# Another order of the model dimension in the expert stage of a hybrid attention and mixture-of-experts layer

**Profiler page.** How to read it: one execution, slowest core, us unless ns; L and a number is a source line. 1 busy time by engine, 2 the same in 40 slices (tenths; PEclk the granted TensorE clock), 3 DMA queues, 4 the chain that set the end, 5 groups by cost and what they waited for, 6 DMA issues and landing times.

```text
span 1161.8 us, 22586 instructions
## 1 busy us (share of the span) xinstructions
PE 992.9 (85%) x9034; PEld 638.3 (55%) x9039; DVE 399.6 (34%) x941; ACT 250.7 (22%) x502; POOL 215.4 (19%) x319
## 2 busy tenths in 40 slices
PE   5999999998989989899999994982887878977892
PEld 4445764456745757677677752432554545555561
DVE  3100838967858656101000002436211112212221
ACT  5011232116755345200000001111111111111110
POOL 1000210201000000030000020003333434444452
PEclk9999999999989999999999997995899999999996
DMA  9642645336000266950300045028699898698734
GB/s 352 226 155 102 233 149 210 120 110 211 1 1 1 74 215 222 320 150 1 121 25 0 1 189 211 34 105 324 265 402 404 328 365 318 209 398 322 258 51 127
DMA packets 70752, 212.35 MB, mean 183 GB/s; under 512 B 10429, under 2 KB 24941, under 8 KB 64210
## 3 DMA queue, kind: packets, MB, share of 16 engines
q1 hardware_dynamic: 55488, 181.77, 41.4%
q0 software_dynamic: 14880, 28.88, 9.7%
q10 hardware_dynamic: 306, 0.56, 0.1%
HBM read 195.21 MB, written 18.08 MB: 184 GB/s over the span
## 4 chain that ended last, share of the span: by engine, by line
PE 59%; DMA 21%; DVE 8%; issue 5%; ACT 4%; POOL 1%; SPq 1%; POOLq 0%; DVEq 0%; ACTq 0%
PE ps L2116 12%; PE ps L1769 10%; DMA mem<-h_rows,mem 9%; DMA expert_rows<-mem 7%; PE ps L2127 6%; PE ps L2222 5%; PE ps L2171 4%; PE ps L1797 3%; PE ps L1816 3%; PE ps L2233 3%; DMA mem<-in_x_sample 2%; PE ps L1712 2%; PE ps L1730 2%; DMA mem<-in_w_in 2%; PE ps L1898 1%
## 5 line engine op out<-in xcount | busy, mean ns | idle before, releaser
L2222 PE MATMUL ps<-mem 128*32 128x256 f32 x3072 | 178.8, 384 | 18.5 <-DVE mem L1650 11.6
L2222 PEld LDWEIGHTS ps<-mem 128*32 128x32 f32 x3072 | 117.5, 111 | 76.1 <-issue 34.5
L2116 PE MATMUL ps<-mem 128*128 128x320 f32 x512 | 139.2, 432 | 1.1 <-DVEq L1427 1.1
L2233 PE MATMUL ps<-mem 128*32 128x256 f32 x1536 | 96.4, 391 | 40.9 <-DVE mem L1643 32.0
L2116 PEld LDWEIGHTS ps<-mem 128*128 128x128 f32 x512 | 97.2, 190 | 41.7 <-issue 1.3
L1769 PE MATMUL ps<-mem 128*128 128x512 f32 (+1 forms) x320 | 113.3, 514 | 1.8 <-ACT mem L969 0.9
L2233 PEld LDWEIGHTS ps<-mem 128*32 128x32 f32 x1536 | 57.7, 112 | 73.8 <-issue 54.2
L1769 PEld LDWEIGHTS ps<-mem 128*128 128x128 f32 x320 | 54.1, 190 | 58.6 <-issue 58.6
L781 POOL TENSOR_TENSOR mem<-mem 128x320 f32<-128x320 f32 x16 | 13.8, 861 | 387.3 <-DVEq L1468 387.3
L826 POOL DMA_INDIRECT expert_rows<-mem x48 | 76.5, 1593 | 42.4 <-POOL mem L824 36.8
L1465 DVE TENSOR_TENSOR mem<-mem,ps 128x320 f32<-128x320 f32 x32 | 15.7, 490 | 192.7 <-PE ps L2127 192.7
(11 more groups left out here) (303 smaller groups left out, 1200.2 us busy)
## 6 DMA issues: line engine op xcount, KB each, us to landing
mem<-in_w_exp_gate SPq DMA_DIRECT2D x16, 2048.0 KB
mem<-in_w_exp_up SPq DMA_DIRECT2D x16, 2048.0 KB, 15.0
mem<-in_w_exp_down SPq DMA_DIRECT2D x16, 2048.0 KB, 14.9
mem<-in_w_ada SPq DMA_DIRECT2D x12, 2048.0 KB, 14.7
mem<-in_w_in SPq DMA_DIRECT2D x9, 2048.0 KB, 14.3
mem<-in_cache_b_k SPq DMA_DIRECT2D x8, 1024.0 KB, 5.5
mem<-in_cache_b_v SPq DMA_DIRECT2D x8, 1024.0 KB, 9.0
mem<-in_w_out SPq DMA_DIRECT2D x2, 2048.0 KB, 11.1
```

Source lines behind the costliest of these rows:

```text
L2116: last = mm(b[:, 0:320], w[:, k, P * (m % 4):P * (m % 4) + P], hT[:, k, 320 * h:320 * h + 320], start=(k == 0), stop=(k == KD - 1))
L2222: last = mm(z[UNIT * q:UNIT * q + UNIT], hxT[:, UNIT * k:UNIT * k + UNIT], w[:, :, 512 * k + P * q:512 * k + P * q + P], start=(k == 0), s ...
L2233: last = mm(bank(2, QRT)[UNIT * q:UNIT * q + UNIT], hidT[:, UNIT * k:UNIT * k + UNIT], mw_down[n % 3][:, k, QRT * q:QRT * q + QRT], start= ...
```

**Timings so far.**

- median of 3 runs: 1163.64 us (1160.83 to 1163.85)
- profiled execution: its time: 1163.85 us
- profiled execution: span of its trace: 1161.8 us
- TensorE busy in matmuls: 992.9 us, 85%
- VectorE, ScalarE, GpSimd busy: 34%, 22%, 19%
- SyncE's DMA queue (q1): 55488 packets, 181.77 MB
- GpSimd's DMA queue (q0): 14880 packets, 28.88 MB
- chain that ended last: TensorE, DMA: 59%, 21%
- of it by line: gathers, scatters: 9%, 7%

**Reference program.**

```python
h = rms_norm(x, p["norm2_g"]) * (1 + sc2) + sh2
x = x + g2 * grouped_moe(h, p["w_router"], p["b_router"], p["w_exp_gate"], p["w_exp_up"], p["w_exp_down"])

def grouped_moe(h, w_router, b_router, w_gate, w_up, w_down):   # D_MODEL 1024, D_EXPERT 512, N_EXPERTS 16, TOP_K 2
    hf = h.reshape(b * t, d)                                    # 640 tokens
    affinity = jax.nn.softmax((hf @ w_router).astype(jnp.float32), axis=-1)
    ...                                                         # best group, its top two experts, gates (640, 16)
    for e in range(N_EXPERTS):
        hidden = jax.nn.silu(hf @ w_gate[e]) * (hf @ w_up[e])
        y = y + gates[:, e:e + 1] * (hidden @ w_down[e])
    return y.reshape(b, t, d)
```

**Change tried.** An element d of the 1024 lay in partition and block so that each partition held eight neighbouring rows of the gate or up weights (16 KB in one run); now block k holds rows 128k to 128k + 127, one row (2 KB) for each partition. The 512 rows of the down weights lay four to a partition (16 KB in one run); now partition 32q + j holds in block b row 128q + 32b + j (runs of 4 KB), and they are fetched in four transfers of 32 partitions each. The h2 rows are written in the matching order (block, quarter, j in place of quarter, j, block), the product of gate and up is written as it lies, without a reordering view, and the router's weights and the turned blocks of h2 follow.

```diff
--- before.py
+++ after.py
@@ -279,7 +279,7 @@
         sg = [[view(O_TMP + 7168 + 640 * i + 320 * j, 320) for j in range(2)] for i in range(2)]
         gb = [[view(O_TMP + 8448 + 640 * i + 320 * j, 320) for j in range(2)] for i in range(2)]
         h2 = [view(O_TMP + 7168 + 1024 * i, 1024) for i in range(2)]
-        by_row = [x.rearrange("p (q k j) -> p q j k", q=4, j=UNIT) for x in h2]
+        by_block = [x.rearrange("p (q b j) -> p b q j", q=4, j=UNIT) for x in h2]
         wr = view(O_OB, 256, "p (k n) -> p k n", k=KD)
         sq_junk = view(O_OB + 256, 1024)
         lgs = [view(O_OB + 1280 + P * i, P) for i in range(2)]
@@ -677,8 +677,13 @@
             def expert_part(n, w):
 
                 k, e = 3 * (n % 3) + w, expert_of(n)
-                src = a[("w_exp_gate", "w_exp_up", "w_exp_down")[w]][0, e]
-                sp.dma_start(mw[k], src.rearrange("(p k) n -> p (k n)", p=P)).then_inc(w_ld[k], 16)
+                if w == 2:
+                    src = a["w_exp_down"][0, e].rearrange("(q b j) n -> q j b n", q=4, j=UNIT)
+                    for q in range(4):
+                        sp.dma_start(mw_down[n % 3][UNIT * q:UNIT * q + UNIT], src[q]).then_inc(w_ld[k], 16)
+                else:
+                    src = a[("w_exp_gate", "w_exp_up")[w]][0, e].rearrange("(k p) n -> p k n", p=P)
+                    sp.dma_start(mw[k].rearrange("p (k n) -> p k n", k=KD), src).then_inc(w_ld[k], 16)
 
             def hold(sm, val):
                 sp.wait_ge(sm, val)
@@ -786,10 +791,10 @@
             pool.dma_start(brb, a["b_router"].unsqueeze(0).broadcast_to([P, NE])).then_inc(brb_ld, 16)
             own(g.memset(wr, 0.0))
             own.settle()
-            by_rows = a["w_router"].rearrange("(q j h b) n -> h b j q n", q=4, j=UNIT, h=2)
+            by_rows = a["w_router"].rearrange("(h b q j) n -> h b j q n", h=2, b=4, q=4)
             for h in range(2):
                 for b in range(4):
-                    pool.dma_start(wr[UNIT * b:UNIT * b + UNIT, h:KD:2, 0:NE], by_rows[h, b]).then_inc(wr_ld, 16)
+                    pool.dma_start(wr[UNIT * b:UNIT * b + UNIT, 4 * h:4 * h + 4, 0:NE], by_rows[h, b]).then_inc(wr_ld, 16)
             for t in range(NT):
                 pool.wait_ge(h2_ready, 2 * t + 2)
                 pool.dma_start(h2d[P * t:P * t + P, :], h2[t % 2]).then_inc(h2_st[t % 2], 16)
@@ -1489,15 +1494,15 @@
                 if t >= 2:
                     result(dve, ("h2T", t - 2, 1))
                     dve.wait_ge(h2_st[t % 2], 16 * (t // 2))
-                def rows(x):
-                    return x.rearrange("p (q j k) -> p q j k", j=UNIT, k=KD)
+                def blocks(x):
+                    return x.rearrange("p (b q j) -> p b q j", q=4, j=UNIT)
 
                 for n in range(2):
-                    dst = by_row[t % 2][:, 2 * n:2 * n + 2]
+                    dst = by_block[t % 2][:, 4 * n:4 * n + 4]
                     c = slice(512 * n, 512 * n + 512)
                     step(v.scalar_tensor_tensor(gated[n], x1[:, t, c], rstd2[:, t:t + 1], m[:, 1024 + 512 * n:1536 + 512 * n],
                                                 ALU.mult, ALU.mult))
-                    v.tensor_tensor(dst, rows(gated[n]), rows(m[:, c]), ALU.add).then_inc(h2_ready, 1)
+                    v.tensor_tensor(dst, blocks(gated[n]), blocks(m[:, c]), ALU.add).then_inc(h2_ready, 1)
 
             def logit_rows(t):
                 r = result(dve, ("lg", t))
@@ -1647,8 +1652,7 @@
                 hold(sil_done, u + 1)
                 if u.__class__ is not int or u:
                     hold(hidT_ready, u)
-                v.tensor_tensor(hid.rearrange("p (k j) -> p j k", k=4), sil.rearrange("p (j k) -> p j k", k=4),
-                                bank(1)[:, 128:256].rearrange("p (j k) -> p j k", k=4), ALU.mult).then_inc(hid_done, 1)
+                v.tensor_tensor(hid, sil, bank(1)[:, 128:256], ALU.mult).then_inc(hid_done, 1)
 
             def turn_hid(u):
 
@@ -2147,7 +2151,7 @@
                 for h in range(2):
                     pe.wait_ge(h2_ready, 2 * t + h + 1)
                     b = may_fill(("h2T", t, h))
-                    filled(("h2T", t, h), turn4(b, [h2[t % 2][:, P * k:P * k + P] for k in range(4 * h, 4 * h + 4)]))
+                    filled(("h2T", t, h), turn4(b, [h2[t % 2][:, P * (2 * q + h):P * (2 * q + h) + P] for q in range(4)]))
 
             def part_logits(t):
                 pe.wait_ge(h2T_ready, t + 1)
@@ -2251,7 +2255,7 @@
                     hold(hxT_ready, u + 1)
                     hold(hid_done, u)
                     gate_up(n, u)
-                    pe.wait_ge(w_ld[3 * (n % 3) + 2], 16 * (n // 3 + 1))
+                    pe.wait_ge(w_ld[3 * (n % 3) + 2], 64 * (n // 3 + 1))
                     down(n, u - 1)
             down(NE - 1, at + units - 1)
```

**Predicted.** Small transfers sharing DMA engines with weights were taken to set two stretches, the loop then bounded by TensorE (249 us) and DMA (251 us): 1163.6 - 14 (x1) - 30 (loop) - 1 (additions, product) = 1119 us, range 1096 to 1145 us.

**Outcome.** The kernel now needs 3.8% more time.

The changed kernel takes 1206.04 us (median of 4 runs, 1200.07 to 1214.89) where the kernel before takes 1162.24 us: 1.0385 times as long, with a 95% interval of 1.0314 to 1.0458. It is slower by about 4%.

What follows compares the result with a forecast made beforehand.

Steps and rivals of the forecast that it cites:

- x1, the residual input, would land 14 us earlier: Before the expert loop: x1 (2.6 MB), issued behind 8.4 MB of weights, lands in 10 to 13 us, not 26.78; 14 saved.
- queues take turns by packet: DMA queues sharing the 16 engines: the larger packet takes the larger share, so x1's 4 KB rows lose to 16 KB runs.
- Gathers and scatters would land in under 5 us: Expert loop: with short weight runs small transfers land in under 5 us; a 128 KB gather had taken 13.10 us.
- the loop would meet the DMA's floor: Expert loop: TensorE runs at its pace until it meets the weights; floors 249 us by TensorE, 251 us by DMA.
- 326 less 30: Expert loop: 276 us possible against 326; 30 of the 50 us taken, as large and small experts idle either side.
- the loop's floor is 96.8 MB at 386 GB/s: Expert loop: all its bytes move at the rate of 2 KB rows, a DMA floor of 251 us.
- strongest way to the other side: Bandwidth-bound loop: gathers gain nothing, down weights onto 32 partitions move at half rate; 1185 us, chance of slower 0.08.
- half of the loss would be hidden: In the slower case, 27 MB of down weights at 193 GB/s add 70 us, of which perhaps 35 aren't hidden.
- The additions and the product, about 1 us: Contiguous additions (1.03 us each, four on the chain) and the product of gate and up together give about 1 us.

**Why the prediction was wrong.**

The kernel was forecast at 1119 us with a range of 1096 to 1145 us, and slower only with a chance of 0.08. It took 1206.04 us, against 1162.24 us before.

**The main cause.** The change fetches the down weights of each expert in four transfers, each onto 32 neighbouring partitions. Those move at about half the rate: where only they are in flight, the 16 DMA engines are fully busy (share 1.03) at 215 GB/s. With the same rows, the same 4 KB runs and the same four transfers of 32 partitions, but written to every fourth partition, the same stretch runs at 410 GB/s and the kernel takes 1116.91 us (one run; its down weights lie in other partitions than those that they are multiplied with, so it measures time only). With the down weights in one transfer of 128 partitions as before, and all the rest of the change kept, it takes 1116.68 us, 0.9603 times the kernel before. With the down weights alone changed and all else as before it takes 1214.93 us, 1.0488 times. So the four transfers onto neighbouring partitions cost about 89 us (1206.04 less 1116.91), and the rest of the change gains about 44 us (1160.53 less 1116.68).

This agrees with what the Trainium skill states in "SBUF — State Buffer", section "Door 1: The DMA port swizzle": the rate of a transfer depends on how many of 16 ports its partitions reach, partitions 0 to 31 reach 8, and their asymptote is put at about 218 GB/s. The 215 GB/s measured here agrees with it. Partitions a step of four apart reach all 16 by the same map, which agrees with the 410 GB/s.

**x1, the residual input, would land 14 us earlier: right, slightly too large.** The prediction read from a fetch of 26.78 us that queues take turns by packet, so that the small packets of the residual's queue lose to 16 KB packets of weights. With weights in 2 KB and 4 KB it lands after 15.22 us, 11.6 us earlier, and with the down weights alone changed, so that gate and up stay in 16 KB runs, it took 27.29 us.

**Gathers and scatters would land in under 5 us and the loop would meet the DMA's floor: right in mechanism.** In the kernel before, VectorE waited 123.4 us for scatters, which landed after 12.4 us in the median, and 39.3 us for gathers. With gate, up and down all in short runs and at the full rate (every fourth partition) it waited 2.4 us for scatters, which landed after 3.5 us, and not at all for gathers. The loop is then bound by weights and TensorE together: from the first matmul to the last scatter 291 us (804.14 to 1095.36), where the prediction had 326 less 30, 296 us. The total of that kernel, 1116.91 us, is 2 us from the forecast of 1119, in part because x1 gained 2 us less and the loop 5 us more than forecast.

**That the loop's floor is 96.8 MB at 386 GB/s: the step that failed.** One rate, read from transfers onto 128 partitions, was put on all bytes of the loop. It nearly held for gate and up (353 to 382 GB/s from 844 to 856 us), not for down (215 GB/s). The loop moved its bytes at a mean of 270 GB/s, took 377 us and not 296, and TensorE waited 86.2 us for weights. The prediction named this case as its strongest way to the other side, half the rate for the down weights, put it at 1185 us and gave slower a chance of 0.08, without a reason for so small a chance: none of its rows has a load onto 32 partitions, so they could not speak against it.

**That half of the loss would be hidden: too hopeful even in that case.** The prediction counted 70 us of extra transfer and took 35 of them as hidden. Against the kernel before the loop is 50.5 us longer (326.2 to 376.7). Against the kernel with every fourth partition, which has the gain from short runs too, it is 85.5 us longer (376.7 less 291.2), more than the whole 70. There is little slack to hide it in: once small transfers no longer wait, the weights set the pace, and SyncE's queue waits only 16 us for free buffers (15 us with every fourth partition) where it waited 241 us before. The down weights of the 13 experts that are fetched in the loop explain 27.3 MB / 215 less 27.3 MB / 376, about 54 us of the 85.5; the slow stretch between two experts (832 to 844 us, at 243, 224 and 254 GB/s) moves 2.9 MB and not only the 2.1 MB of one expert's down weights, so other packets seem to go slowly along with them. How the rest divides wasn't tried. TensorE pays as well: against the kernel with every fourth partition its gate and up matmuls take 411 ns in the mean for 391, 13 us more busy time in sum. Its granted clock falls to 0.50, the lower of its two levels, in the waits for weights and is still there when work resumes; as the weights set the pace, this time need not add to the loop.

**The additions and the product, about 1 us: right in sum.** The addition that writes h2 fell from 1.03 to 0.69 us, for four of them on the chain 1.4 us. The product of gate and up fell from 364 to 286 ns, but with its reordering view and the long runs of the down weights put back the kernel took 1116.68 us, so no gain from it is seen.

**What to carry to other kernels.**

A floor made of bytes over a rate is only as good as the shape that the rate was read from: for each load ask which partitions it writes in one transfer, how long its runs are and what the outermost dimension of its source is, and take the rate from a stretch with that shape. Here a DMA share near 1 with a low rate (1.03, 215 GB/s) was a slow path and not a lack of traffic; a low share with a low rate while transfers were queued (0.26, 106 GB/s) was few engines. Where a small transfer that others wait for shares the engines with a bulk load, look at the runs of the bulk load: with gate and up in runs of 2 KB instead of 16 KB this kernel took 4% less time, though the rate fell a little (381 GB/s in place of about 400), and TensorE hardly waited for scatters any more.

**What the runs showed of the hardware that was not expected.**

- Four transfers onto 32 neighbouring partitions, issued back to back, don't add up to the full rate even though together they write all 128: 215 GB/s at a share of 1.03, against 410 for the same transfers onto every fourth partition.
- A transfer onto 128 partitions whose source was cut into four groups of 32 rows, so that its outermost dimension was 4, ran at 106 GB/s with a mean share of 0.26 for the 16 engines, and the kernel took 1364.82 us. With 128 neighbouring rows as the outermost dimension of the source, the same sizes ran at 412 GB/s and the kernel took 1114.32 us (one run, which measures time only, as the rows lie in other blocks than those that they are multiplied with). The Trainium skill states the rule in "DMA: Bandwidth & Descriptors", section "Why a DMA increments its semaphore by 16 and not by 1": the engines of a transfer are the largest number up to 16 that divides the outermost dimension of both sides. The share of 0.26 agrees with 4 engines of 16.
- Issuing a load can take long: in the changed kernel, from 827 us on, one issue of up weights held SyncE's queue for 11 to 17 us, where it took 0.4 to 1.4 us in the kernel before. With the down weights alone changed, and up still in 16 KB runs, it took 0.4 to 1.4 us too; with all in short runs and the down weights onto every fourth partition, 8 to 10 us. So it came with the 2 KB runs, and grew where the weights moved slowly. In the chain of waits this stands as the queue's own time.
